# Transposed probability tiles as one stream in runs of four, and value products three units behind, in the last attention stage of a decoder trunk

## The chip, the cores and the metric

The kernel runs on one core of a Trainium2 chip. The metric is the device time of one execution in microseconds (us); lower is better. Five engines work side by side, each through its own list of instructions in order: PE (TensorE, the matrix engine, whose weight loads are shown as PEld), DVE (VectorE), ACT (ScalarE), POOL (GpSimd) and SP (which issues DMA). They wait for each other by semaphores, which the program sets by hand.

## The reference, cut to what matters

A hybrid decoder layer over 1024 tokens: one input projection, then three mixers (differential attention, banded attention with sinks, and native sparse attention, "nsa"), an output projection, and a final norm. The change touches the selected-block branch and the window branch of the nsa mixer. For each of 8 heads both compute

```
for branch in (window of 512 keys, chosen blocks of the full causal range):
    s = q k^T * scale - slope * distance          (masked)
    p = softmax(s)
    o_branch = p v
o = gate0 * o_cmp + gate1 * o_selected + gate2 * o_window
```

## The kernel before

The kernel has five phases one after the other. The change is in the fourth, `nsa_phase`. It cuts the work into `UN` = 128 units: 8 heads (`HU` = 16 units each), in a head first the window branch and then the full branch, and in a branch the eight query tiles of 128 rows in the order `QT_ORDER` = 7, 3, 6, 2, 5, 1, 4, 0. A unit's probabilities fill 128 rows and one column tile of 128 keys per entry of `tiles[n]`. The tile counts of a head's units 0 to 15 are 5, 4, 5, 3, 5, 2, 5, 1 (window) and 8, 4, 7, 3, 6, 2, 5, 1 (full), so 66 tiles.

Each unit n goes through a chain of steps. The names in brackets are those by which the text speaks of them:

1. PE forms the scores into one of two PSUM buffers (`scores(n)`, lines 1817 and 1818).
2. DVE adds the distance bias and finds the maximum (the bias of n, `add_bias(n)`, line 1705).
3. ACT takes the exponential in place in `n_probs`, of which there are `PS` = 4 buffers (the exponential of n, `exponentials(n)`, line 1636).
4. PE transposes each tile of 128x128 into `n_turned`, of which there are `TS` = 3 buffers of one PSUM bank, four tiles wide (`turn(n)`, line 708).
5. ACT copies a transposed run out of PSUM as float16 (the high part, `high_part(n)`, line 1646).
6. DVE computes what the rounding left and writes it as float16 (the low part, `low_part(n)`, line 1714); this frees the PSUM buffer.
7. PE multiplies high and low part by the values, three matmuls a tile (`values(n)`, lines 716 and 718).

After eight units DVE scales the branch's output and POOL adds it to the result (the write-out, `write_out`, lines 1721 to 1726).

`softmax_chunks` cuts each unit's tiles into runs of at most four, never across units: a unit of 5 tiles has a run of 4 and a run of 1. Each head has 24 runs, the stage 192.

The order of work is written out by hand, and each engine keeps to it:

- ACT: exponential of n+1, then the high parts of n.
- DVE: bias of n+2, then the low parts of n; at n % 8 == 2 the write-out follows.
- PE: scores(n+2), turn(n), values(n-2).

Three slices of the output weights (`SPLIT_AT`, units 72, 88 and 100) and three key stacks (units 1, 58 and 66) are converted on ACT in between, behind the high parts of their unit. The key stacks also take a DVE operation behind the low parts.

Of the kernel before, what the change touches and what calls it, by code (L numbers as in the profile page):

```python
# [28 lines left out]
ALU = mybir.AluOpType  # L29
ACT = mybir.ActivationFunctionType  # L30
# [6 lines left out]
NT = S // P  # L37
HD = 64
# [5 lines left out]
PSCALE = 2.0 ** 14  # L44
# [652 lines left out]
def softmax_chunks(tiles_of_unit):  # L697
    runs = [chunks_of(t) for t in tiles_of_unit]
    before = [0]
    for r in runs:  # L700
        before.append(before[-1] + len(r))
    return runs, before


def transpose_run(pe, nc, dst, src, run, first, ident):
    for j, kt in enumerate(run):
        c = (kt - first) * P
        mm = nc.tensor.transpose(dst[:, j, :], src[:, c:c + P], ident[:, :])  # L708
    return mm


def values_run(nc, out, ph, pl, run, v_of_tile, opens, closes, parts=2):
    for j, kt in enumerate(run):
        v = v_of_tile(kt)
        for part in range(parts):
            nc.tensor.matmul(out, ph[:, j, :], v[:, part, :], start=(opens and j == 0 and part == 0), stop=False)
        for part in range(parts - 1):
            mm = nc.tensor.matmul(out, pl[:, j, :], v[:, part, :], start=False,
                                  stop=(closes and j == len(run) - 1 and part == parts - 2))
    return mm  # L720


def diff_phase(nc, sig, feat_dram, gate_dram, w_feat, xh, xl, ring, stacks, va, ya, yr, ident, bias, bias_in, dist_full,
# [809 lines left out]
def nsa_phase(nc, feat_dram, gate_dram, stacks, vbs, vw, ya, yr, ident, vscale, glog, unsel, keys_high, keys_low, raw, wl, gates,  # L1533
              lam_size, w_out, bf, bw, win_in, subln):
    HU = 2 * NT
    UN = C_H * HU
    tiles = []
    for n in range(UN):
        qt = QT_ORDER[n % NT]
        tiles.append(list(range(max(qt - 4, 0), qt + 1)) if n % HU < NT else list(range(qt + 1)))  # L1540
    runs, before = softmax_chunks(tiles)
    AHEAD = 2
    PS, TS, GS = 4, 3, 6
    GU = RC * HU
    SLABS = 3
    MASKED = [qt for qt in QT_ORDER if qt >= SEL_T]
# [5 lines left out]
    with ExitStack() as ctx:  # L1552
# [66 lines left out]
        @block.scalar  # L1619
        def _(act):  # L1620
            def stack(j):
                act.wait_ge(raw_in[j % 2], 32 * ((j + 1) // 2))
                if j >= 2:
                    act.wait_ge(scored, GU - NT if j % 2 == 0 else GU)
                nc.scalar.copy(kh[j % 2], raw[:, j % 2, :]).then_inc(stack_high, 1)

            def split(s):
                act.wait_ge(w_loaded, 16 * (2 + s + 1))
                act.wait_ge(scored, GU if s < 2 else 6 * HU)
                nc.scalar.copy(stacks[:, 2 * s:2 * s + 2, :], raw[:, :, :]).then_inc(w_high, 1)  # L1630

            def exponentials(n):
                w = len(tiles[n]) * P
                hb, qt = n // NT, QT_ORDER[n % NT]
                act.wait_ge(biased, n + 1)
                nc.scalar.activation(pr[:, n % PS, 0:w], pr[:, n % PS, 0:w], ACT.Exp, scale=-1.0,  # L1636
                                     bias=nmax[:, hb % 4, qt:qt + 1], accum_out=sums[:, hb % 4, qt:qt + 1]).then_inc(exped, 1)

            def high_part(n):
                for i, run in enumerate(runs[n]):  # L1640
                    g = before[n] + i
                    act.wait_ge(turned, g + 1)
                    if g >= GS:
                        act.wait_ge(valued, g + 1 - GS)
                    k = len(run)
                    nc.scalar.activation(pth[:, g % GS, 0:k, :], tp[g % TS][:, 0:k, :], ACT.Copy,  # L1646
                                         scale=PSCALE).then_inc(t_high, 1)

            exponentials(0)
            for n in range(UN):  # L1650
                if n + 1 < UN:
                    exponentials(n + 1)
                high_part(n)
                if n == 1:
                    stack(1)
                if key_stack_at(n):
                    stack(key_stack_at(n))
                if n in SPLIT_AT:
                    split(SPLIT_AT.index(n))

        @block.vector
        def _(dve):
# [29 lines left out]
            def add_bias(n):  # L1692
                w = len(tiles[n]) * P
                at = score_layout(len(tiles[n]))[0]
                h, br, qt = place(n)
                if n == 0:
                    dve.wait_ge(win_in, 16)
                if n >= PS:
                    dve.wait_ge(turned, before[n + 1 - PS])
                dve.wait_ge(scored, n + 1)  # L1700
                b = bw[:, CW - w:CW] if br == 0 else bf[:, S - w:S]
                if br == 1 and qt >= SEL_T:
                    dve.wait_ge(masked, SEL_T * (h // RC) + MASKED.index(qt) + 1)
                    b = mb[:, MASK_COLS[qt - SEL_T][0]:MASK_COLS[qt - SEL_T][1]]
                nc.vector.tensor_tensor_reduce(out=pr[:, n % PS, 0:w], in0=sc[n % 2][:, at:at + w], in1=b,  # L1705
                                               scale=-slope8(h), scalar=BIG, op0=ALU.add, op1=ALU.min,
                                               accum_out=nmax[:, n // NT % 4, qt:qt + 1]).then_inc(biased, 1)

            def low_part(n):
                for i, run in enumerate(runs[n]):  # L1710
                    g = before[n] + i
                    dve.wait_ge(t_high, g + 1)
                    k = len(run)
                    nc.vector.scalar_tensor_tensor(out=ptl[:, g % GS, 0:k, :], in0=tp[g % TS][:, 0:k, :], scalar=PSCALE,  # L1714
                                                   in1=pth[:, g % GS, 0:k, :], op0=ALU.mult,
                                                   op1=ALU.subtract).then_inc(t_low, 1)

            def write_out(hb):
                h, br = hb // 2, hb % 2
                s = sums[:, hb % 4, :]  # L1720
                ch.link(nc.vector.reciprocal(s, s))
                ch.link(nc.vector.tensor_tensor(s.unsqueeze(2), s.unsqueeze(2), gate_of(h, 2 - br), ALU.mult))
                dve.wait_ge(valued, before[NT * (hb + 1)])
# [79 lines left out]
        def _(pe):  # L1803
# [16 lines left out]

            def turn(n):
                pe.wait_ge(exped, n + 1)
                for i, run in enumerate(runs[n]):
                    g = before[n] + i
                    if g >= TS:
                        pe.wait_ge(t_low, g + 1 - TS)
                    transpose_run(pe, nc, tp[g % TS], pr[:, n % PS, :], run, tiles[n][0], ident).then_inc(turned, 1)

            def values(n):
                h, br, qt = place(n)  # L1830
                hb = n // NT
                g_of = h // RC
                if n % NT == 0 and hb >= 2:
                    pe.wait_ge(headed, hb - 1)
                for i, run in enumerate(runs[n]):
                    g = before[n] + i
                    pe.wait_ge(t_low, g + 1)
                    values_run(nc, ov[hb % 2][:, HD * qt:HD * (qt + 1)], pth[:, g % GS], ptl[:, g % GS], run,
                               lambda kt: vbs[:, kt, KV + g_of, :, :] if br == 1 else vw[:, kt, g_of, :, :],
                               i == 0, i == len(runs[n]) - 1).then_inc(valued, 1)  # L1840
# [12 lines left out]

def out_phase(nc, x, gate_dram, final_row, out, stacks, ya, yr, ident, raw, wl, gates):
# [303 lines left out]
```

## Time and profile before

| | us |
|---|---|
| median of 3 runs | 852.61 |
| lowest and highest | 850.64, 853.04 |
| the profiled execution | 855.04 |
| its span (first to last instruction in the profile) | 853.2 |
| of it the stage of the change, 531 to 747 us | 216 |

The profiled execution is 2.43 us above the median, and 1.84 us of its time lie outside its span. Engines are given with busy time; the trace has a start and a duration for each instruction. Two instructions of one engine overlap in the trace by their start-up and drain, so the time that one occupies its engine is best read from its start to the start of the next.

### The profile page before, as it was taken

The page shows a single profiled execution, that of the slowest core. Times are in us where ns is not written, and L with a number is a line of the kernel's source. Part 1 is how long each engine was busy: PE and PEld are TensorE (multiplying, and loading weights), DVE is VectorE, ACT ScalarE, POOL GpSimd, SP SyncE. Part 2 cuts the span into 40 slices and gives each one's busy share as a digit, 9 for nine tenths or more (in the row PEclk, how much of TensorE's full clock was granted, in tenths as well). Part 3 has the DMA queues.
Part 4 walks back from the last instruction along what each step waited for, and adds up shares of the span by engine and source line. Part 5 has one row for each costly group of instructions (what it writes and reads, how often), then busy time and mean ns, then how long its engine had stood idle before and what let it go on. Part 6 is the DMA issues. An engine that isn't in the chain of part 4 may idle for free. (4 is left out here: it accounts for less than half of the span.)

```text
span 853.2 us, 16051 instructions
## 1 busy us (share of the span) xinstructions
PE 770.1 (90%) x6224; PEld 658.4 (77%) x6224; DVE 569.4 (67%) x1333; ACT 424.3 (50%) x964; POOL 125.7 (15%) x69
## 2 busy tenths in 40 slices
PE   4899999898898989877989998889998989889996
PEld 4799988676677767666868887778887888778885
DVE  6962111046889998838746987999998889823332
ACT  5631111132656565636743331868888988721221
POOL 0000000020000000002115422333031342132220
PEclk9999999999999999869999998999999999979998
DMA  7211124334242422144135331400001111034421
GB/s 298 105 66 59 38 99 131 103 99 135 62 116 67 133 71 66 50 111 130 40 92 159 100 88 52 112 2 3 2 2 51 51 51 51 3 122 148 147 99 50
DMA packets 31644, 71.82 MB, mean 84 GB/s; under 512 B 5072, under 2 KB 13648, under 8 KB 30544
## 3 DMA queue, kind: packets, MB, share of 16 engines
q1 hardware_dynamic: 31568, 70.78, 27.2%
q8 instruction: 50, 0.82, 0.4%
q14 instruction: 26, 0.21, 0.1%
HBM read 54.52 MB, written 16.25 MB: 83 GB/s over the span
## 5 line engine op out<-in xcount | busy, mean ns | idle before, releaser
L1636 ACT ACTIVATE n_probs<-n_probs,n_negated_max 128x640 f32<-128x640 f32 (+7 forms) x128 | 94.2, 736 | 36.2 <-DVE n_negated_max L1705 36.1
L1714 DVE SCALAR_TENSOR_TENSOR n_probsT_low<-n_turned,n_probsT_high 128x512 f16<-128x512 f32 (+3 forms) x192 | 94.3, 519 | 14.8 <-ACT n_probsT_high L1646 12.7
L708 PE MATMUL n_turned<-identity,n_probs 128*128 128x128 f32 x528 | 82.0, 279 | 12.0 <-ACT n_probs L1636 8.4
L1646 ACT ACTIVATE n_probsT_high<-n_turned 128x512 f16<-128x512 f32 (+3 forms) x192 | 80.1, 452 | 2.4 <-PE n_turned L708 1.6
L1817 PE MATMUL n_scores<-w_and_keys_high,stacks 128*128 128x256 f32 (+2 forms) x192 | 75.6, 394 | 5.3 <-DVE n_negated_max L1705 4.0
L708 PEld LDWEIGHTS n_turned<-identity,n_probs 128*128 128x128 f32 x528 | 59.7, 142 | 25.5 <-ACT n_probs L1636 23.9
L1818 PE MATMUL n_scores<-w_and_keys_low,stacks 128*128 128x256 f32 (+2 forms) x192 | 62.2, 334 | 0.0
L622 PE MATMUL nat<-stacks,xT_high 128*128 128x256 f32 (+1 forms) x192 | 56.0, 292 | 2.5 <-issue 2.2
L623 PE MATMUL nat<-stacks,xT_high 128*128 128x256 f32 (+1 forms) x192 | 55.2, 287 | 0.0
L624 PE MATMUL nat<-stacks,xT_low 128*128 128x256 f32 (+1 forms) x192 | 55.1, 287 | 0.0
L2013 PE MATMUL o_acc<-stacks,o_yT_high 128*128 128x512 f32 x128 | 51.8, 405 | 2.7 <-POOL o_yT_low L1986 2.7
L837 ACT ACTIVATE a_probsT_high<-a_turned 128x512 f16<-128x512 f32 (+3 forms) x48 | 21.8, 489 | 62.6 <-PE a_turned L708 62.6
L180 PE MATMUL a_projected<-xT_high,w_and_keys_high 128*128 128x512 f32 x128 | 51.9, 406 | 0.7 <-ACT staged L189 0.7
L181 PE MATMUL a_projected<-xT_low,w_and_keys_high 128*128 128x512 f32 x128 | 51.4, 402 | 0.0
L182 PE MATMUL a_projected<-xT_high,w_and_keys_low 128*128 128x512 f32 x128 | 51.1, 399 | 0.0
L2015 PE MATMUL o_acc<-stacks,o_yT_low 128*128 128x512 f32 x128 | 50.9, 398 | 0.0
L2014 PE MATMUL o_acc<-w_out_low,o_yT_high 128*128 128x512 f32 x128 | 50.9, 397 | 0.0
L164 POOL TENSOR_TENSOR w_and_keys_low<-w_raw,w_and_keys_high 128x1024 fp32r<-128x1024 f32 x7 | 17.5, 2499 | 221.5 <-ACT w_and_keys_high L149 221.2
L827 ACT ACTIVATE branches_b_c<-branches_b_c,a_negated_max 128x1024 f32<-128x1024 f32 (+7 forms) x64 | 49.4, 775 | 0.8 <-DVE a_negated_max L895 0.8
L895 DVE CUSTOM_DVE_ANT_0 branches_b_c<-a_scores,bias_full 128x1024 f32<-128x1024 f32 (+7 forms) x64 | 47.0, 752 | 1.0 <-PE a_scores L970 0.7
L1961 DVE TENSOR_TENSOR o_residual<-o_acc,o_residual 128x512 f32<-128x512 f32 x16 | 11.1, 691 | 52.9 <-PE o_acc L2015 52.9
L637 PE MATMUL x_transposed<-xT_high,w_and_keys_high 128*128 128x512 f32 x112 | 44.0, 393 | 0.0
(258 smaller groups left out, 2184.9 us busy)
## 6 DMA issues: line engine op xcount, KB each, us to landing
w_raw<-in_w_feat SPq DMA_DIRECT2D x23, 512.0 KB, 4.1
features<-staged SPq DMA_DIRECT2D x30, 256.0 KB, 2.6
a_raw<-features SPq DMA_DIRECT2D x36, 128.0 KB, 2.7
s_raw<-features SPq DMA_DIRECT2D x18, 256.0 KB, 4.2
branches_b_c<-in_x SPq DMA_DIRECT2D x8, 512.0 KB, 6.2
silu_gates<-staged SPq DMA_DIRECT2D x16, 256.0 KB, 2.0
gatesT<-silu_gates SPq DMA_DIRECT2D x8, 512.0 KB, 5.2
keys_and_w_out_raw<-in_w_out SPq DMA_DIRECT2D x4, 1024.0 KB, 4.9
```

The lines of the kernel that those rows point to most:

```text
L180: self.nc.tensor.matmul(bank[:, :], a, self.xh[:, k, cols], start=(k == 0), stop=False)
L181: self.nc.tensor.matmul(bank[:, :], a, self.xl[:, k, cols], start=False, stop=False)
L622: nc.tensor.matmul(nat[n % 4][:, 0:cols], xh[:, k, part], a[:, k, 0:cols], start=(k == 0), stop=False)
L623: nc.tensor.matmul(nat[n % 4][:, 0:cols], xh[:, k, part], b[:, k, 0:cols], start=False, stop=False)
L624: mm = nc.tensor.matmul(nat[n % 4][:, 0:cols], xl[:, k, part], a[:, k, 0:cols], start=False, stop=(k == KT - 1))
L708: mm = nc.tensor.transpose(dst[:, j, :], src[:, c:c + P], ident[:, :])
L1636: nc.scalar.activation(pr[:, n % PS, 0:w], pr[:, n % PS, 0:w], ACT.Exp, scale=-1.0, bias=nmax[:, hb % 4, qt:qt + 1], accum_out=sums[:, hb ...
L1646: nc.scalar.activation(pth[:, g % GS, 0:k, :], tp[g % TS][:, 0:k, :], ACT.Copy, scale=PSCALE).then_inc(t_high, 1)
L1714: nc.vector.scalar_tensor_tensor(out=ptl[:, g % GS, 0:k, :], in0=tp[g % TS][:, 0:k, :], scalar=PSCALE, in1=pth[:, g % GS, 0:k, :], op0=ALU ...
L1817: nc.tensor.matmul(out, q, kh[br][:, keys], start=True, stop=False)
L1818: mm = nc.tensor.matmul(out, q, kl[br][:, keys], start=False, stop=True)
L2013: nc.tensor.matmul(acc[n % 4][:, :], yh[:, i % 2, k, :], wh[:, k, cols], start=(k == 0), stop=False)
```

## The change

The class `TileRuns` replaces the cut by unit. It numbers all 528 tiles of the stage in one stream and cuts it every four tiles, whatever unit they are of: 132 runs, each of which fills its PSUM bank. A unit owns pieces of runs (`pieces[n]`; 220 in all): PE transposes its piece into its slots and signals only when the fourth slot is filled. The high and low parts of a run are issued at the unit in which the run ends (`ended_by(n)`), always 512 columns wide. Since 66 tiles are not a multiple of four, even and odd heads (counted from 0) are cut differently. The number of runs that end in units 0 to 15 is

```
even head: 1 1 1 1 1 1 1 0   2 1 2 1 1 1 1 0
odd head:  1 1 2 0 2 0 1 1   2 1 1 1 2 0 1 1
```

A unit's values can now need a run that ends one unit later (80 units), or two later (8 units: the seventh unit of a branch of 5 tiles, followed by a unit of 1 tile). PE multiplies values(n-3) instead of values(n-2), the write-out moves to n % 8 == 3, and the buffers of high and low parts grow from `GS` = 6 to 8. The bias of n+2 overwrites the probabilities of n-2, and so waits for the whole of the last run that has a tile of n-2.

```diff
+class TileRuns:
+    def __init__(self, tiles_of_unit):
+        self.first = [0]
+        for t in tiles_of_unit:
+            self.first.append(self.first[-1] + len(t))
+        self.pieces, self.pieces_before, self.pieces_at_end = [], [0], {}
+        for n, t in enumerate(tiles_of_unit):
+            own, at = [], 0
+            while at < len(t):
+                run, slot = divmod(self.first[n] + at, 4)
+                k = min(4 - slot, len(t) - at)
+                own.append((run, slot, t[at:at + k]))
+                at += k
+            ...
+    def ended_by(self, n):
+        return range(self.first[n] // 4, self.first[n + 1] // 4)
+    def up_to(self, n):
+        return (self.first[n + 1] - 1) // 4 + 1
...
-    runs, before = softmax_chunks(tiles)
-    AHEAD = 2
-    PS, TS, GS = 4, 3, 6
+    runs = TileRuns(tiles)
+    AHEAD, LAG = 2, 3
+    PS, TS, GS = 4, 3, 8
...
             def high_part(n):
-                for i, run in enumerate(runs[n]):
-                    g = before[n] + i
+                for g in runs.ended_by(n):
                     act.wait_ge(turned, g + 1)
                     if g >= GS:
-                        act.wait_ge(valued, g + 1 - GS)
-                    k = len(run)
-                    nc.scalar.activation(pth[:, g % GS, 0:k, :], tp[g % TS][:, 0:k, :], ACT.Copy,
+                        act.wait_ge(valued, runs.pieces_at_end[g - GS])
+                    nc.scalar.activation(pth[:, g % GS, :, :], tp[g % TS][:, :, :], ACT.Copy,
                                          scale=PSCALE).then_inc(t_high, 1)
...
                 if n >= PS:
-                    dve.wait_ge(turned, before[n + 1 - PS])
+                    dve.wait_ge(turned, runs.up_to(n - PS))
...
             def low_part(n):
-                for i, run in enumerate(runs[n]):
-                    g = before[n] + i
+                for g in runs.ended_by(n):
                     dve.wait_ge(t_high, g + 1)
...
-                if n % NT == 2 and n > NT:
+                if n % NT == LAG and n > NT:
                     write_out(n // NT - 1)
...
             def turn(n):
                 pe.wait_ge(exped, n + 1)
-                for i, run in enumerate(runs[n]):
-                    g = before[n] + i
-                    if g >= TS:
+                for g, slot, run in runs.pieces[n]:
+                    if slot == 0 and g >= TS:
                         pe.wait_ge(t_low, g + 1 - TS)
...
-                if n >= 2:
-                    values(n - 2)
-            values(UN - 2)
-            values(UN - 1)
+                if n >= LAG:
+                    values(n - LAG)
+            for n in range(UN - LAG, UN):
+                values(n)
```

How this moves the instructions is shown at two places. The first is DVE in the third head (head 2, an even one), from the first write-out of the head on. `bias_window`, `n_bias_chosen` and `bias_full` mark a bias step (ISA, its second row reads out the maximum), `n_probsT_low` a low part; 128x640 is a unit of 5 tiles. Before, from the bias of the head's unit 5 to that of its unit 8:

```order
L1705 ISA n_probs,n_negated_max<-n_scores,bias_window 128x256
L1705 ISA n_negated_max 128x1
L1714 SCALAR_TENSOR_TENSOR n_probsT_low<-n_turned,n_probsT_high 128x384
L1705 ISA n_probs,n_negated_max<-n_scores,bias_window 128x640
L1705 ISA n_negated_max 128x1
L1714 SCALAR_TENSOR_TENSOR n_probsT_low<-n_turned,n_probsT_high 128x512
L1714 SCALAR_TENSOR_TENSOR n_probsT_low<-n_turned,n_probsT_high 128x128
L1705 ISA n_probs,n_negated_max<-n_scores,bias_window 128x128
L1705 ISA n_negated_max 128x1
L1714 SCALAR_TENSOR_TENSOR n_probsT_low<-n_turned,n_probsT_high 128x256
L1705 ISA n_probs,n_negated_max<-n_scores,n_bias_chosen 128x1024
```

With the change, from the low part of unit 3 to the same bias:

```order
L1740 SCALAR_TENSOR_TENSOR n_probsT_low<-n_turned,n_probsT_high 128x512
L1747 RECIPROCAL n_sums<-n_sums 128x8
L1748 TENSOR_TENSOR n_sums<-n_sums,gate_logits 128x8
L1752 TENSOR_TENSOR n_out<-n_outp,n_sums 128x512
L1733 ISA n_probs,n_negated_max<-n_scores,bias_window 128x640
L1733 ISA n_negated_max 128x1
L1740 SCALAR_TENSOR_TENSOR n_probsT_low<-n_turned,n_probsT_high 128x512
L1733 ISA n_probs,n_negated_max<-n_scores,bias_window 128x128
L1733 ISA n_negated_max 128x1
L1740 SCALAR_TENSOR_TENSOR n_probsT_low<-n_turned,n_probsT_high 128x512
L1733 ISA n_probs,n_negated_max<-n_scores,n_bias_chosen 128x1024
```

Each unit has one low part of 512 columns, where it had 384, 512 and 128, or 256 columns, and the write-out now stands behind the low part of unit 3 instead of in front of the bias of unit 5. The second place is ACT in the window branch of the fourth head (head 3, an odd one), with exponentials (`n_probs,n_sums`) and high parts (`n_probsT_high`). Before, from the high parts of its unit 0 on:

```order
L1646 ACTIVATE n_probsT_high<-n_turned 128x512
L1646 ACTIVATE n_probsT_high<-n_turned 128x128
L1636 ACTIVATE n_probs,n_sums<-n_probs,n_negated_max 128x640
L1646 ACTIVATE n_probsT_high<-n_turned 128x512
L1636 ACTIVATE n_probs,n_sums<-n_probs,n_negated_max 128x384
L1646 ACTIVATE n_probsT_high<-n_turned 128x512
L1646 ACTIVATE n_probsT_high<-n_turned 128x128
L1636 ACTIVATE n_probs,n_sums<-n_probs,n_negated_max 128x640
L1646 ACTIVATE n_probsT_high<-n_turned 128x384
```

With the change, from the exponential of its unit 2 on:

```order
L1666 ACTIVATE n_probs,n_sums<-n_probs,n_negated_max 128x640
L1674 ACTIVATE n_probsT_high<-n_turned 128x512
L1666 ACTIVATE n_probs,n_sums<-n_probs,n_negated_max 128x384
L1674 ACTIVATE n_probsT_high<-n_turned 128x512 x2
L1666 ACTIVATE n_probs,n_sums<-n_probs,n_negated_max 128x640
L1666 ACTIVATE n_probs,n_sums<-n_probs,n_negated_max 128x256
L1674 ACTIVATE n_probsT_high<-n_turned 128x512 x2
L1666 ACTIVATE n_probs,n_sums<-n_probs,n_negated_max 128x640
```

Units 2 and 4 have two full runs each, units 3 and 5 none, so that here two exponentials stand behind one another.

## Rows read from the trace of the kernel before

**Rows 1.** The page: busy time, share of the span and instructions of each engine.
```profile
PE 770.1 (90%) x6224; PEld 658.4 (77%) x6224; DVE 569.4 (67%) x1333; ACT 424.3 (50%) x964; POOL 125.7 (15%) x69
```

**Rows 2.** Busy time by stretch: the stage, then one head between two write-outs.
```profile
531.00:747.00 216.00, 196.86 (x2509) 176.19 (x2510) 194.81 (x520) 179.11 (x455) 58.32 (x31) 0.98 0.12 34
...
594.71:619.03 24.32, 23.66 (x313) 21.42 (x313) 23.01 (x62) 21.20 (x57) 2.56 (x2) 1.00 0.01 3
```

**Rows 3.** Who waited for whom in 531 to 745 us: total, times, longest.
```profile
ACT n_probs L1636 <- DVE n_negated_max L1705: 36.1, 47, 7.6
...
DVE n_probsT_low L1714 <- ACT n_probsT_high L1646: 12.7, 25, 2.0
...
DVE n_probs L1705 <- PE n_scores L1818: 2.3, 2, 1.9
```

**Rows 4.** Groups by shape in 531 to 745 us: busy us, mean ns | idle before.
```profile
L1714 DVE SCALAR_TENSOR_TENSOR n_probsT_low<-n_turned,n_probsT_high 128x512 f16<-128x512 f32 x88 | 59.9, 688 | 9.7 <-ACT n_probsT_high L1646 9.0
...
L1714 DVE SCALAR_TENSOR_TENSOR n_probsT_low<-n_turned,n_probsT_high 128x128 f16<-128x128 f32 x56 | 15.7, 282 | 0.5
```

**Rows 5.** Timeline of DVE behind a write-out: start, duration, line, step [wait].
```profile
594.27 0.19 DVE L1721 RECIPROCAL n_sums<-n_sums 128x8 f32<-128x8 f32 x1
...
595.32 0.41 DVE L1705 CUSTOM_DVE_ANT_0 n_probs<-n_scores,bias_window 128x256 f32<-128x256 f32 x1
...
595.65 0.55 DVE L1714 SCALAR_TENSOR_TENSOR n_probsT_low<-n_turned,n_probsT_high 128x384 f16<-128x384 f32 x1
596.12 0.81 DVE L1705 CUSTOM_DVE_ANT_0 n_probs<-n_scores,bias_window 128x640 f32<-128x640 f32 x1
596.86 0.08 DVE L1705 DVE_READ_ACCUMULATOR2_ANT n_negated_max<- 128x1 f32 x1
596.89 0.89 DVE L1714 SCALAR_TENSOR_TENSOR n_probsT_low<-n_turned,n_probsT_high 128x512 f16<-128x512 f32 x2
597.69 0.28 DVE L1705 CUSTOM_DVE_ANT_0 n_probs<-n_scores,bias_window 128x128 f32<-128x128 f32 x1
597.90 0.08 DVE L1705 DVE_READ_ACCUMULATOR2_ANT n_negated_max<- 128x1 f32 x1
598.20 0.42 DVE L1714 SCALAR_TENSOR_TENSOR n_probsT_low<-n_turned,n_probsT_high 128x256 f16<-128x256 f32 x1 [0.22 <-ACT n_probsT_high L1646]
598.55 1.21 DVE L1705 CUSTOM_DVE_ANT_0 n_probs<-n_scores,n_bias_chosen 128x1024 f32<-128x1024 f32 x1
```

**Rows 6.** Timeline of ACT over the same stretch.
```profile
595.77 0.51 ACT L1636 ACTIVATE n_probs<-n_probs,n_negated_max 128x256 f32<-128x256 f32 x1 [0.89 <-DVE n_negated_max L1705]
...
596.28 0.74 ACT L1646 ACTIVATE n_probsT_high<-n_turned 128x512 f16<-128x512 f32 x2
596.98 0.83 ACT L1636 ACTIVATE n_probs<-n_probs,n_negated_max 128x640 f32<-128x640 f32 x1
...
597.81 0.36 ACT L1646 ACTIVATE n_probsT_high<-n_turned 128x256 f16<-128x256 f32 x1
```

**Rows 7.** A full run's hand-over from ACT to DVE at the head's end.
```profile
614.38 0.74 ACT L1646 ACTIVATE n_probsT_high<-n_turned 128x512 f16<-128x512 f32 x2
...
614.99 0.89 DVE L1714 SCALAR_TENSOR_TENSOR n_probsT_low<-n_turned,n_probsT_high 128x512 f16<-128x512 f32 x2 [0.42 <-ACT n_probsT_high L1646]
```

**Rows 8.** An output weight slice on ACT (unit 72), and DVE behind it.
```profile
653.92 1.90 ACT L1630 CAST stacks<-keys_and_w_out_raw 128x2048 fp32r<-128x2048 f32 x1
...
657.37 0.69 DVE L1714 SCALAR_TENSOR_TENSOR n_probsT_low<-n_turned,n_probsT_high 128x512 f16<-128x512 f32 x1 [2.03 <-ACT n_probsT_high L1646]
```

**Rows 9.** Timeline of PE: scores of 8 tiles, turn and values of 5.
```profile
597.00 0.50 PE L1817 MATMUL n_scores<-w_and_keys_high,stacks 128*128 128x512 f32 x1
...
598.04 0.71 PE L708 MATMUL n_turned<-identity,n_probs 128*128 128x128 f32 x5
598.58 0.22 PE L716 MATMUL n_outp<-values_window,n_probsT_high 128*128 128x64 f16 x2
...
599.02 0.48 PE L1817 MATMUL n_scores<-w_and_keys_high,stacks 128*128 128x512 f32 x1
```

More of the change, by code:

```diff
@@ L720, in values_run @@
     return mm
+class TileRuns:
[11 more added lines that the diff above has]
+                at += k
+            self.pieces.append(own)
+            self.pieces_before.append(self.pieces_before[-1] + len(own))
+            for i, (run, _, _) in enumerate(own):
+                self.pieces_at_end[run] = self.pieces_before[n] + i + 1
+    def ended_by(self, n):
+        return range(self.first[n] // 4, self.first[n + 1] // 4)
+    def up_to(self, n):
+        return (self.first[n + 1] - 1) // 4 + 1
 def diff_phase(nc, sig, feat_dram, gate_dram, w_feat, xh, xl, ring, stacks, va, ya, yr, ident, bias, bias_in, dist_full,
@@ L1709, in low_part @@
             def low_part(n):
-                for i, run in enumerate(runs[n]):
-                    g = before[n] + i
+                for g in runs.ended_by(n):
                     dve.wait_ge(t_high, g + 1)
-                    k = len(run)
-                    nc.vector.scalar_tensor_tensor(out=ptl[:, g % GS, 0:k, :], in0=tp[g % TS][:, 0:k, :], scalar=PSCALE,
-                                                   in1=pth[:, g % GS, 0:k, :], op0=ALU.mult,
+                    nc.vector.scalar_tensor_tensor(out=ptl[:, g % GS, :, :], in0=tp[g % TS][:, :, :], scalar=PSCALE,
+                                                   in1=pth[:, g % GS, :, :], op0=ALU.mult,
                                                    op1=ALU.subtract).then_inc(t_low, 1)
@@ L1722, in write_out @@
                 ch.link(nc.vector.tensor_tensor(s.unsqueeze(2), s.unsqueeze(2), gate_of(h, 2 - br), ALU.mult))
-                dve.wait_ge(valued, before[NT * (hb + 1)])
+                dve.wait_ge(valued, runs.pieces_before[NT * (hb + 1)])
                 if hb >= 2:
@@ L1822, in turn @@
                 pe.wait_ge(exped, n + 1)
-                for i, run in enumerate(runs[n]):
-                    g = before[n] + i
-                    if g >= TS:
+                for g, slot, run in runs.pieces[n]:
+                    if slot == 0 and g >= TS:
                         pe.wait_ge(t_low, g + 1 - TS)
-                    transpose_run(pe, nc, tp[g % TS], pr[:, n % PS, :], run, tiles[n][0], ident).then_inc(turned, 1)
+                    mm = transpose_run(pe, nc, tp[g % TS][:, slot:slot + len(run), :], pr[:, n % PS, :], run, tiles[n][0], ident)
+                    if slot + len(run) == 4:
+                        mm.then_inc(turned, 1)
             def values(n):
@@ L1834, in values @@
                     pe.wait_ge(headed, hb - 1)
-                for i, run in enumerate(runs[n]):
-                    g = before[n] + i
+                for i, (g, slot, run) in enumerate(runs.pieces[n]):
                     pe.wait_ge(t_low, g + 1)
-                    values_run(nc, ov[hb % 2][:, HD * qt:HD * (qt + 1)], pth[:, g % GS], ptl[:, g % GS], run,
+                    part = slice(slot, slot + len(run))
+                    values_run(nc, ov[hb % 2][:, HD * qt:HD * (qt + 1)], pth[:, g % GS, part, :], ptl[:, g % GS, part, :], run,
                                lambda kt: vbs[:, kt, KV + g_of, :, :] if br == 1 else vw[:, kt, g_of, :, :],
-                               i == 0, i == len(runs[n]) - 1).then_inc(valued, 1)
+                               i == 0, i == len(runs.pieces[n]) - 1).then_inc(valued, 1)
             scores(0)
```

## The prediction, made blind

> **What bounds the kernel now.** I read the page's busy shares first: PE is busy for 90% of the span [rows 1], but the change touches one stage, so the shares of that stage decide. There PE, DVE and ACT are busy for 197, 195 and 179 of 216 us [rows 2]: no engine is free by a wide margin. The list of waits says who holds whom: DVE waits 12.7 us for ACT's high parts in 25 places, and only 2.3 us for scores of PE; ACT waits 36.1 us for DVE's maxima [rows 3]. PE's busy time counts drains that overlap, and DVE hardly ever waits for it. So DVE, with what ACT makes it wait, sets the pace. One quiet head shows it: 24.32 us from write-out to write-out, DVE busy 23.01, idle 1.31 [rows 2].
>
> The timelines show why DVE waits at all. DVE runs bias(n+2), low(n); ACT runs exponential(n+1), high(n). Thus the low part of n needs a high part that stands behind an exponential, which itself needs the bias of n+1. In rows 5 and 6 the bias of the 5-tile unit 6 ends its issue at 596.86, its exponential starts at 596.98, the high part of unit 5 at 597.81, and DVE takes its low part at 598.20, having finished the short bias of unit 7 (128 columns) at 597.90 [rows 5, 6]. That is the reader's pattern: a long exponential on ACT against a short bias on DVE.
>
> **What a step occupies**, start to next start. DVE, bias of 1, 2, 5 tiles: 0.21, 0.33, 0.74 us, so B(k) = 0.075 + 0.133k. Low part of 3, 4 and 1, and 2 tiles: 0.47, 0.80, 0.35, so L(k) = 0.07 + 0.135k a run; a full run is 0.61 [rows 5]. The write-out takes 595.32 − 594.27 = 1.05 [rows 5]. ACT, exponential of 2 and 5 tiles: 0.51 and 0.83, so X(k) = 0.30 + 0.106k; bias end to exponential 0.12 [rows 5, 6]. A full high part's start to its low part: 614.99 − 614.38 = 0.61 (I step with 0.60) [rows 7]; one of 2 tiles 0.39 [rows 5, 6], so 0.17 + 0.107k. ACT is free again after two high parts of 4 and 1 tiles in 0.70 to 0.76 [rows 6, 7]; I take 0.50 for a full one.
>
> **Removed: 60 high and 60 low parts** (192 runs to 132). The tiles are the same 528, so DVE loses 60 fixed parts of 0.07: **−4.2 us**, or with the rounded step −3.9, 0.49 a head. By durations it would look like more: 688 ns for four tiles and 282 for one leave 147 ns fixed [rows 4], 8.8 us in all, but consecutive steps overlap by that difference. ACT loses some 9 us, which by itself is worth nothing: it waits 36 us already [rows 3]. The Trainium skill (Perfetto Trace Analysis, Optimizing Scalar/DVE Operations) puts DVE's fixed part at about 125 ns for PSUM; with it the saving would be 7.5 us. The same section says that where these engines aren't saturated but leave bubbles on others, smaller instructions can finish sooner; that is ACT's place here, and it speaks against this change.
>
> **Moved: the wait of each low part.** For a unit with DVE between bias(n+1) and low(n) the wait is
>
> wait(n) = 0.12 + X(n+1) + first high part of n − [lows issued at n−1 + B(n+2)], if positive.
>
> Two things in it change. Odd units had a first run of 1 to 3 tiles (0.28 to 0.49); now 0.60. The low parts in front were 0.80 for a 5-tile unit; now 0.61, and 0 behind a unit in which no run ends. I carried this step by step through a head, from bias(1) to bias(17), with ACT not starting before it is free.
>
> - Before: waits of 0.50, 0.29, 0.31, 0.12, 0.11, 0.31, 0.23 at units 0, 1, 5, 7, 8, 9, 13 and 0.02 elsewhere, sum 1.89; the write-out ahead of unit 3 and 11 covers 0.26 and 0.12 there. Head: 24.55. The trace has 24.32 [rows 2], so the working is 0.23 high; it finds the traced 0.22 of unit 5 [rows 5] as 0.31 and the 0.42 of unit 0 [rows 7] as 0.50.
> - After, even head: 0.09, 0.35, 0.57, 0.70, 0.28, 0.09, 0.70 at units 0, 1, 3, 5, 9, 11, 13, and 0.50 in front of bias(10) (below), sum 3.28. Example, unit 5: 0.12 + 0.81 + 0.60 − (0.61 + 0.21) = 0.7. Head: 25.77.
> - After, odd head: 0.13 in front of bias(2), then 0.57, 0.23, 0.64, 0.06, 0.70, 0.37, 0.09 at 0, 1, 7, 9, 11, 14, 15, sum 2.79; the moved write-out covers 0.48 of unit 4. Head: 24.58.
>
> The mean is 25.18 against 24.55: +0.63 a head, the saved 0.49 included. Eight heads: **+5.0 us**.
>
> **Added: a wait of the bias for the last run of n−2.** Eight units end two units later. At unit 8 of an even head bias(10) needs the first two transposes of unit 8: exponential 1.15 after bias(8), then about 0.45 on PE, 1.7 in all, against 1.22 of DVE work: the 0.50 above. Behind it stand low(8) and all later work of DVE; since low(8) would have waited 0.43 anyway, most of it is no loss. At all other units the run is complete in time.
>
> **Moved: values(n−3).** Where a run ends one unit late, values(n−3) needs the low part of n−2, which values(n−2) needed before: nothing is lost. The eight double cases need low(n−1): PE stands some 0.8 us, and behind it scores and the next turn. The nearest rows give scores of 8 tiles in 1.04, a turn of 5 in 0.54 and values of 5 in 0.44 [rows 9]; in the even head they fit in front of the next bias by 0.4, in the odd head they come 0.1 to 0.4 late. Four odd heads: **+1.3 us**, with 0 and 2.6 as ends. PE otherwise gets big and small steps mixed, which I put at nothing: the cover is that DVE waits for scores only 2.3 us now [rows 3], and if it were gone the 2.6 stands for it. The stream's longer last run costs **+0.3** in the drain.
>
> **One-off work that covers the new waits.** The weight slice at unit 100 keeps ACT 1.90 us, and now makes DVE wait 2.03 instead of 0.23 at such a place [rows 8]. With the write-out moved behind unit 3, it stands in the same place as this slice (head 6, unit 4) and covers it: **−1.6**. The slices at 72 and 88 stay exposed. The key stacks' DVE work at units 58 and 66 and the sum of squares at unit 12 now stand in front of new waits of 0.70, 0.57 and 0.70: together **−1.6** (ends 0 and −2.0).
>
> **Sum:** +5.0 + 1.3 + 0.3 − 1.6 − 1.6 = **+3.4 us**. The profiled execution is 855.04 and would become 858.4; the median of the runs, 852.61, becomes **856.0**. GS of 8, the start of the stage and the other stages cost nothing.
>
> **The rivals.**
> *Grouping pays (faster).* DVE is the pace-setter, 60 low parts go, and the idle time of a head stays at 1.31: 852.6 − 3.9 = 848.7. For it: DVE's share of 95% in the quiet head [rows 2], and ACT's 9 us less. It decides at an idle time of 1.8 us a head; above that the change loses. Against it: ACT's shorter work doesn't come ahead of the exponential on which the wait rests.
> *They cancel.* The waits grow by the 0.49 that the work falls, because my stepping puts each of them 0.08 too high or the moved write-out covers more: 852.6.
> *The hand-overs across units bind (slower still).* The wait for turned and the late values(n−3) hold PE and with it the scores, and no cover works: 5.0 + 2.6 + 0.3 = +7.9, 860.5. Against it: PE's 2.3 us of blame now.
> That the change doesn't do what it says is excluded by the order of instructions.
>
> **How the numbers follow.** Forecast (waits outgrow the saving, 856.0, its own range 853 to 860) 0.50; grouping pays 0.23; cancel 0.17; hand-overs 0.10. About 0.3%, 2.6 us, is what a measurement of this kernel can tell from no change; above 855.2 lie 0.37 of the forecast and the last rival, below 850.0 the first rival, between them the rest. Faster 0.23, same 0.30, slower 0.47. Signs of both kinds hold much of the chance, so the range goes from 848 to 861.
>
> **What would show it.** In the profile after: 132 low parts of 688 ns; DVE's busy time in the stage down by about 4; DVE's wait for high parts up from 12.7 to above 20; the even head longer than the odd by about 1 us; waits of 0.4 to 0.7 at units 3, 5, 13 (even), 0, 7, 11 (odd); a wait of some 0.5 for turned tiles in front of bias(10) of even heads; the long wait at the slice of unit 100 gone. The prediction is wrong if high parts wait for PE's turns instead, or if the waits stay near 13 us: then the first rival holds.

## The result

The change makes the kernel slower. In the first comparison the median went from 852.83 to 860.57 us (4 runs each), ratio 1.0088, 95% interval 1.0054 to 1.0123. A second comparison with more runs gave 858.86 against 851.99 us, ratio 1.0079 (1.0055 to 1.0103), so +6.9 us. The forecast was 856.0 us, +3.4, with a range of 848 to 861; its own range, without those of its rivals, was 853 to 860.

The page of the changed kernel, as [rows 1]: busy time, share and instructions of each engine.

```profile
PE 769.8 (90%) x6224; PEld 657.7 (77%) x6224; DVE 568.3 (66%) x1273; ACT 420.5 (49%) x904; POOL 125.6 (15%) x69
```

Sixty instructions fewer on DVE and on ACT, and the same matmuls. Busy time by stretch, as [rows 2]: the stage (in a window 5 us longer than before's), and the even head between the same two write-outs.

```profile
531.00:752.00 221.00, 195.54 (x2507) 173.75 (x2504) 190.53 (x460) 173.91 (x395) 58.29 (x31) 0.98 0.12 34
...
598.74:624.04 25.30, 23.10 (x305) 20.69 (x303) 22.36 (x54) 19.69 (x46) 2.55 (x2) 1.00 0.01 3
```

The second row is the one to read: DVE is busy for 22.36 us in this head, 0.65 less than before, and the head takes 25.30 us, 0.98 more. DVE's idle time in it went from 1.31 to 2.94. The write-out has moved by a unit, so the two windows do not hold the same low parts; the section on the prediction measures a head between the same bias steps. The list of waits of the stage, as [rows 3]: total, times, longest.

```profile
ACT n_probs L1666 <- DVE n_negated_max L1733: 43.9, 55, 7.5
DVE n_probsT_low L1740 <- ACT n_probsT_high L1674: 18.8, 31, 1.8
...
PE n_scores L1843 <- DVE n_negated_max L1733: 9.5, 18, 1.6
...
DVE n_probs L1733 <- PE n_turned L708: 3.5, 8, 0.6
...
PE n_turned L708 <- DVE n_probsT_low L1740: 2.1, 6, 0.5
```

DVE's wait for high parts grew from 12.7 to 18.8 us, and 3.5 us in 8 places are new, for turned tiles. The one group of low parts that is left, as [rows 4]:

```profile
L1740 DVE SCALAR_TENSOR_TENSOR n_probsT_low<-n_turned,n_probsT_high 128x512 f16<-128x512 f32 x132 | 88.6, 687 | 19.8 <-ACT n_probsT_high L1674 18.8
```

Now the same place of the same head as in [rows 5, 6], first DVE, then ACT (start, duration, step, wait).

```profile
600.09 0.68 DVE L1740 SCALAR_TENSOR_TENSOR n_probsT_low<-n_turned,n_probsT_high 128x512 f16<-128x512 f32 x1
600.69 0.28 DVE L1733 CUSTOM_DVE_ANT_0 n_probs<-n_scores,bias_window 128x128 f32<-128x128 f32 x1
600.89 0.08 DVE L1733 DVE_READ_ACCUMULATOR2_ANT n_negated_max<- 128x1 f32 x1
601.64 0.69 DVE L1740 SCALAR_TENSOR_TENSOR n_probsT_low<-n_turned,n_probsT_high 128x512 f16<-128x512 f32 x1 [0.66 <-ACT n_probsT_high L1674]
...
604.60 0.08 DVE L1733 DVE_READ_ACCUMULATOR2_ANT n_negated_max<- 128x1 f32 x1
605.28 1.09 DVE L1733 CUSTOM_DVE_ANT_0 n_probs<-n_scores,n_bias_chosen 128x896 f32<-128x896 f32 x1 [0.60 <-PE n_turned L708]
```

```profile
600.20 0.83 ACT L1666 ACTIVATE n_probs<-n_probs,n_negated_max 128x640 f32<-128x640 f32 x1 [1.57 <-DVE n_negated_max L1733]
...
601.03 0.58 ACT L1674 ACTIVATE n_probsT_high<-n_turned 128x512 f16<-128x512 f32 x1
601.51 0.39 ACT L1666 ACTIVATE n_probs<-n_probs,n_negated_max 128x128 f32<-128x128 f32 x1
```

The exponential of unit 6 still takes from 600.20 to 601.03. Before, a high part of 2 tiles followed and DVE got it 0.39 us later; now one of 4 tiles follows and takes 0.61. DVE in turn comes earlier, with one low part of 0.60 instead of 0.80 in front. Both differences add up to the step from 0.22 to 0.66 us at unit 5. The last row on DVE is the new wait: bias(10) stands for the first two transposes of unit 8.

### The profile page after: what moved, and what is told of

The parts are those of the page before. It is cut to its first block and busy times, and to the rows that moved or that the text cites. A ratio compares the mean times of both kernels' runs of the same rounds, so it can differ in the third digit from the quotient of the medians.

```text
span 858.1 us, 15782 instructions
## 1 busy us (share of the span) xinstructions
PE 769.8 (90%) x6224; PEld 657.7 (77%) x6224; DVE 568.3 (66%) x1273; ACT 420.5 (49%) x904; POOL 125.6 (15%) x69
## 5 line engine op out<-in xcount | busy, mean ns | idle before, releaser
L1740 DVE SCALAR_TENSOR_TENSOR n_probsT_low<-n_turned,n_probsT_high 128x512 f16<-128x512 f32 x132 | 88.6, 687 | 19.8 <-ACT n_probsT_high L1674 18.8
L1674 ACT ACTIVATE n_probsT_high<-n_turned 128x512 f16<-128x512 f32 x132 | 74.4, 583 | 1.2 <-PE n_turned L708 1.0
L1843 PEld LDWEIGHTS n_scores<-w_and_keys_high,stacks 128*128 128x128 f32 x192 | 37.1, 193 | 16.0 <-DVE n_negated_max L1733 11.0
```

What stands on the lines that cost most here:

```text
L1674: nc.scalar.activation(pth[:, g % GS, :, :], tp[g % TS][:, :, :], ACT.Copy, scale=PSCALE).then_inc(t_high, 1)
L1740: nc.vector.scalar_tensor_tensor(out=ptl[:, g % GS, :, :], in0=tp[g % TS][:, :, :], scalar=PSCALE, in1=pth[:, g % GS, :, :], op0=ALU.mult, ...
L1843: nc.tensor.matmul(out, q, kh[br][:, keys], start=True, stop=False)
```

## The experiments

All times are medians, compared with those of the kernel before on the same chip. Theory A is that of the prediction: full-width high parts behind a long exponential, and the work that covers such waits. Theory B: the hand-overs of runs across units. Theory C: the shift of values and write-out by one unit.

**The changed kernel and the kernel before once more.**

> The changed kernel once more, with more runs, to size its loss. Its trace has the stage 4 us longer than that of before and the two heads 1.0 and 0.6 us longer each, so 5 to 7 us from the heads; the first comparison gave +7.5 with 4.6 to 10.5. Theory A: +5 to +7 us.

858.86 us, +6.9 (+4.7 to +8.8). The even head above takes 25.30 us again. Not all stretches agree as well: head 0 is 0.65 us longer than in the first trace and head 1 0.61. The granted clock was 0.73 in 539 to 545 us and 0.72 in 569 to 575 us here, where the first trace has 1.00.

> The kernel before against itself, as a control and for a second trace of it: within 2 us. Its first trace starts the stage 1 to 2 us earlier than all others and has a slower output phase; if that was this one execution, the second trace starts the stage near 533 us like the others.

851.99 against 851.99 us, ratio 0.9993 (0.9973 to 1.0013). The same head takes 24.34 us. The stage, from the first bias to the last write-out, takes 210.0 us here and 210.5 in the first trace of before; in the two traces of the changed kernel 215.9 and 214.7. Where the stage starts varies from 531.2 to 537.3 us over the traces of all kernels, without order, so the lengths of heads are a finer measure than spans. They need a look at the clock too. One stretch of the first trace of before, between the write-outs of head 1, takes 13.35 us where the second trace and the same stretch of head 7 take 12.81. DVE waits there 0.45 us for scores that it does not wait for in the second trace. The granted clock (third number from the end) in 569 to 575 us, first trace and second; the second, which runs 2.8 us later, has 1.00 all through these heads. 1.00 is the upper of the clock's two levels, 2.4 GHz, and 0.72 a mean of both.

```profile
569.00:575.00 6.00, 6.00 (x64) 5.70 (x63) 5.26 (x16) 4.25 (x13) 4.39 (x2) 0.72 0.01 1
```

```profile
569.00:575.00 6.00, 4.37 (x55) 3.61 (x55) 5.85 (x19) 3.90 (x12) 1.55 (x2) 1.00 0.00 1
```

That the first profiled execution of before stood 2.4 us above the median lies outside the stage: from the last write-out to the end it took 4.4 us more than the second. The two phases, first trace and second:

```profile
742.46:853.20 110.74, 98.72 (x463) 81.59 (x459) 35.77 (x54) 23.98 (x42) 23.08 (x17) 0.93 0.33 110
```

```profile
744.82:851.20 106.38, 96.42 (x464) 80.34 (x460) 36.93 (x54) 24.17 (x42) 23.64 (x17) 0.98 0.35 114
```

The lower clock goes with it but need not be the whole cause: in the first trace of the changed kernel this phase took 109.6 us at 0.97, in the second 107.5 at 0.95.

**The shift alone, runs cut as before.**

```diff
-    PS, TS, GS = 4, 3, 6
+    AHEAD, LAG = 2, 3
+    PS, TS, GS = 4, 3, 8
...
-                if n % NT == 2 and n > NT:
+                if n % NT == LAG and n > NT:
...
-                if n >= 2:
-                    values(n - 2)
+                if n >= LAG:
+                    values(n - LAG)
...
```

> Runs cut by unit as before; only values(n-3), the write-out at n % 8 == 3 and GS of 8 are taken from the change. Theory A (full-width runs wait behind long exponentials on ACT; the shift by itself only moves the cover of the write-out): the same as before to +3 us, since the write-out no longer covers the waits of 0.26 and 0.12 us ahead of units 3 and 11, 0.38 a head and 3.0 in all. Theory B (runs that cross units, with their hand-overs, cost the time): 0. Theory C (the three-unit shift of values and write-out costs it): +5 us or more of the measured +7.7.

855.29 against 852.04 us, ratio 1.0045 (1.0029 to 1.0061): +3.3, a little above theory A's upper end of 3; the interval, 2.5 to 5.2 us, leaves theory C's 5 just inside. In the trace the head goes from 24.32 to 24.75 us, and 0.42 a head would be 3.4 in eight. The stage as a whole grew by only 1.3 (210.0 to 211.3), since the weight slice at unit 100 and the key stacks came under the moved write-out: the slice's stretch fell from 14.54 to 13.39 us. The trace shows which wait came out from under the write-out: the low part of unit 3, which now stands in front of it.

```profile
620.83 0.56 DVE L1714 SCALAR_TENSOR_TENSOR n_probsT_low<-n_turned,n_probsT_high 128x384 f16<-128x384 f32 x1 [0.23 <-ACT n_probsT_high L1646]
621.74 0.69 DVE L1726 TENSOR_TENSOR n_out<-n_outp,n_sums 128x512 f32<-128x512 f32 x1
```

**The stream with the write-out back in its old place.**

```diff
-                if n % NT == LAG and n > NT:
+                if n % NT == 2 and n > NT:
```

> The changed kernel with the write-out back at n % 8 == 2, so that it stands in front of the low parts of units 3 and 11 again. Theory A: it covers waits of 0.53 and 0.1 us (even heads) and 0.6 us (odd heads, unit 11), and uncovers 0.48 of unit 4 in odd heads: 3 us faster than the changed kernel, +4 to +5 us against before. Theory B: no more than 1 us from the changed kernel. Theory C: most of the loss is gone, within 2 us of before.

856.14 us, ratio 1.0052 (1.0026 to 1.0077): +4.4 by the ratio, 2.7 us less than the changed kernel by the medians. The two intervals overlap (+2.2 to +6.6 and +4.7 to +8.8), so the traces have to size the step. From the second write-out to the sixth, two heads, the changed kernel takes 50.74 us and this one 49.77, so the moved write-out costs the stream 0.97 a pair of heads, 3.9 in all. Against it, the slice at unit 100 is exposed again (its stretch is 14.98 us, in the changed kernel 14.03 and 13.89), and so are the key stacks: the stage takes 214.0 us, 0.7 and 1.9 less than in the two traces of the changed kernel. So what the move costs in all lies between 0.7 and 3.3 us over the two cuts, and these experiments do not narrow it further; the rest of the loss, some 4 us or more, goes to the cut of the runs. Theory C as it was meant, values three units behind, is not needed for either.

**One dose of the suspected cause in the kernel before.** Only ACT's copies get wider; the added columns are not used.

```diff
-                    k = len(run)
+                    k = 4 if i == 0 and n >= HU else len(run)
                     nc.scalar.activation(pth[:, g % GS, 0:k, :], tp[g % TS][:, 0:k, :], ACT.Copy,
```

> The kernel before with one dose of the suspected cause: from the second head on, the first high part of every unit is 512 columns wide on ACT, also where the unit has only 1 to 3 tiles; low parts, turns and values are as before (the added columns are not used). Theory A (the wider first high part, behind the next exponential, is what DVE waits for): the waits at units 5, 7 and 13 grow by 0.22, 0.32 and 0.22 us, 0.7 to 1.0 a head, so +5 to +7 us over seven heads, with DVE's own work unchanged. Theory B (hand-overs across units): 0, since nothing crosses and ACT has 36 us of idle time.

859.81 us (855.06 to 860.23), ratio 1.0072 (1.0046 to 1.0098): +6.1 by the ratio, as theory A has it, and clear of theory B's nothing. In the trace a head grows by 0.63 us (24.34 to 24.97 between the write-outs of the even head), a little under the 0.7 to 1.0 expected; seven heads make 4.4, within the interval of the runs (3.9 to 8.4). No run crosses a unit here. Of the list of waits, ACT for DVE's maxima and DVE for high parts (12.7 us before):

```profile
ACT n_probs L1636 <- DVE n_negated_max L1705: 34.5, 46, 7.5
DVE n_probsT_low L1714 <- ACT n_probsT_high L1646: 18.3, 39, 2.2
```

At unit 5 the low part of 256 columns, which had waited 0.22 us [rows 5], waits 0.43:

```profile
599.17 0.42 DVE L1714 SCALAR_TENSOR_TENSOR n_probsT_low<-n_turned,n_probsT_high 128x256 f16<-128x256 f32 x1 [0.43 <-ACT n_probsT_high L1646]
```

**The changed kernel without the wait for turned tiles.**

```diff
-    PS, TS, GS = 4, 3, 8
+    PS, TS, GS = 5, 3, 7
```

> The changed kernel with five buffers of probabilities instead of four (and GS of 7 to make room), so that the bias of n+2 no longer overwrites those of n-2 and the waits for turned tiles (0.60 us at unit 8 of even, 0.28 at unit 0 of odd heads) go. Theory A: low(8) and low(0) then wait 0.4 and 0.2 longer for their high parts; at most 1.5 us faster than the changed kernel. Theory B: 3.5 us or more faster, as the waits are worth their length.

(GS of 7 makes room for the fifth buffer of probabilities.) 858.14 against 852.20 us, ratio 1.0070 (1.0044 to 1.0096). The changed kernel's is 1.0079: at most a few tenths of a per cent are in it. In the traces a pair of heads takes 50.50 us instead of 50.74, 1.0 us in four pairs, as theory A has it. The waits list shows why; DVE's row for turned tiles is gone, and its wait for high parts has grown by 3.2 us, nearly the 3.5 that went.

```profile
DVE n_probsT_low L1740 <- ACT n_probsT_high L1674: 22.0, 37, 2.0
```

**Low parts one unit later, in both cuts.**

```diff
-                low_part(n)
+                if n >= 1:
+                    low_part(n - 1)
```

(values and write-out move with it: n-4 and n % 8 == 4 in the stream, n-3 and n % 8 == 3 in the old cut, which also has GS of 8)

> The changed kernel with the low parts one unit later on DVE (behind the bias of n+2 come the low parts of n-1) and values(n-4). The runs, the pieces and the waits for turned tiles stay. Theory A: DVE finds the high parts ready, its waits for ACT fall from 18.8 us to under 5, and the stage is 12 to 17 us shorter than in the changed kernel: 5 to 9 us faster than before. Theory B: the waits for turned tiles and for late pieces stay, so at most 5 us come back: +3 us or more against before.

> The kernel before (runs cut by unit) with the low parts one unit later on DVE, values(n-3), the write-out at n % 8 == 3, GS of 8. If the three PSUM buffers of a run hold as long as needed, its 12.7 us of waits for ACT go and it is 8 to 11 us faster than before. But three short runs are only one and a half to two units here: turn(n) has to wait for low parts that now stand one unit later, and I expect this to take most of it back: -4 to +6 us against before. If it is as fast as the stream with late low parts, the stream is worth nothing by itself.

864.05 us, ratio 1.0146 (1.0119 to 1.0174), and 873.62 us, ratio 1.0257 (1.0238 to 1.0275). My expectation of a gain in the stream failed, and the old cut lost 21.6 us where I expected −4 to +6. The step that I expected did happen: in the stream DVE's wait for high parts is down to 1.5 us. But a low part also frees its PSUM buffer, and so PE waits in front of its turns, its scores come late, and DVE waits for those.

```profile
PE n_turned L708 <- DVE n_probsT_low L1740: 18.9, 23, 2.0
DVE n_probs L1733 <- PE n_scores L1846: 15.2, 22, 2.5
ACT n_probsT_high L1674 <- PE n_turned L708: 14.9, 25, 1.6
```

The stream is 9.6 us faster than the old cut under this load. Its full runs make three PSUM buffers last for more units, which would explain it, but the two also differ in where values and write-out stand, so this is argued and not shown. In the kernel before nothing asks for such a gain: its turns waited for a low part once, 0.2 us.

**Exponentials and high parts in pairs on ACT, in both cuts.**

```diff
+                if n % 2 == 1:
+                    high_part(n)
                 if n + 1 < UN:
                     exponentials(n + 1)
-                high_part(n)
+                if n % 2 == 0:
+                    high_part(n)
```

> The changed kernel with one move on ACT: at odd units the high parts come before the next exponential, so that ACT's order is exponential 2k, exponential 2k+1, high 2k, high 2k+1. Nothing else changes; runs still cross units. Theory A (a full-width high part stands behind the long exponential of the next even unit): DVE's waits at units 3, 5, 11, 13 (even heads) and 7, 11 (odd heads) go, its waits for ACT fall from 18.8 to under 8 us, and it is 8 to 14 us faster than the changed kernel, 2 to 7 faster than before. Theory B (hand-overs across units): at most 3 us faster than the changed kernel, since the waits for turned tiles and the late pieces stay.

> The kernel before with the same move on ACT. Theory A: its waits at units 1, 5, 7, 9, 13 (0.1 to 0.3 us each) go, those of units 0 and 8 and the three slices stay: 4 to 8 us faster than before. With the waits gone in both, the stream should then be worth its shorter DVE work, 3.9 us, less its waits for turned tiles (0.6 and 0.28 us in each pair of heads, 3.5 us): the two within 3 us of each other. Theory B: the stream with pairs is 5 us or more behind this one.

858.06 us, ratio 1.0060 (1.0041 to 1.0080), and 877.55 us, ratio 1.0298 (1.0264 to 1.0332). I had expected both to be faster than before, by 2 to 7 and 4 to 8 us, so both expectations failed, and neither theory foresaw it. In the stream DVE's wait for high parts fell only from 18.8 to 15.4 us. The long exponential in front of a high part is also the time in which PE turns that unit; behind a short one ACT waits for the turn, and DVE for ACT. The kernel before with pairs:

```profile
ACT n_probsT_high L1646 <- PE n_turned L708: 32.1, 65, 0.9
...
DVE n_probsT_low L1717 <- ACT n_probsT_high L1646: 26.4, 39, 1.1
```

Before, ACT waited for a turn 1.1 us in all in the second trace. So these two runs don't tell A from B; they say that ACT's order was doing two jobs.

**The changed kernel with two units of lag.**

```diff
-    AHEAD, LAG = 2, 3
+    AHEAD, LAG = 2, 2
```

> The changed kernel with values(n-2) and the write-out at n % 8 == 2. Theory A: values now need low parts that DVE issues in the same or the last unit in 10 of 16 units, and PE waits in front of the next scores; but the write-out covers unit 3 again. Between the stream with the write-out alone moved back (+4.4) and 8 us more than it: +5 to +12 against before. Theory C (the third unit of lag itself costs time): faster than +4.

865.36 us, ratio 1.0162 (1.0133 to 1.0191): +13, a little over my upper end of 12. PE now stands in front of its values, and all behind it are late:

```profile
PE n_outp L716 <- DVE n_probsT_low L1740: 24.2, 42, 1.9
```

Against the stream with three units of lag and the same write-out (856.14 us) that is 9 us: the stream needs the third unit. No run here changes the lag alone in the old cut, but with lag and write-out both moved it loses only 3.3 us, so the lag can cost little by itself.

**The kernel before with the weight slices under the write-out.** This follows from the unit 100 of the changed kernel, where the slice had become nearly free.

```diff
-    SPLIT_AT = (GU + 8, GU + 24, 6 * HU + 4)
+    SPLIT_AT = (GU + 11, GU + 27, 6 * HU + 3)
```

> The kernel before with the three weight slices one unit behind a write-out on ACT (units 75, 91 and 99 instead of 72, 88 and 100), where ACT has about 1 us of idle time behind DVE's write-out. Cover theory: each of the three waits of 2 us shrinks to about 1, so 2 to 4 us faster than before. If what hid the slice of unit 100 in the changed kernel was something else: no change.

847.98 against 852.20 us, ratio 0.9948 (0.9932 to 0.9964): 4.4 us faster than before by the ratio, a little more than the 2 to 4 expected, and the fastest kernel of this study. The first slice and the low part behind it, as [rows 8]:

```profile
659.30 1.89 ACT L1630 CAST stacks<-keys_and_w_out_raw 128x2048 fp32r<-128x2048 f32 x1
...
662.21 1.02 DVE L1714 SCALAR_TENSOR_TENSOR n_probsT_low<-n_turned,n_probsT_high 128x512 f16<-128x512 f32 x2 [0.59 <-ACT n_probsT_high L1646]
```

DVE's wait at a slice is 0.59 us, where it was 2.03, of which 0.23 stood there anyway. The three stretches with a slice shrink by 3.4 us together, and the stage by as much (210.0 to 206.6). A stream with this edit was not tried; nor was a fourth PSUM buffer for the turned tiles, for which there is no bank.

## Why the prediction held, and where it was off

- **The number.** The 860.57 of the first comparison lies above the forecast's own range and on the number of the last rival, 860.5; the 858.86 of the second lies inside. That both are within 848 to 861 owes something to the width of that range. The rival's mechanism did not come with its number: DVE's wait for scores is 2.5 us, where it was 2.3, and taking away the waits for turned tiles brought back about 1 us.
- **DVE sets the pace, and its waits for ACT decide.** Right. In the even head DVE's work fell by 0.65 us and its idle time rose by 1.63.
- **Removed work, 0.49 us a head.** Over two heads (573.30 to 624.04 us after, 569.84 to 619.03 before) DVE's busy time fell from 46.14 to 45.23, by 0.91, with 0.98 forecast. Counting by start to start was right: by durations it would have been 2.2. With the 125 ns of the Trainium skill (Perfetto Trace Analysis, Optimizing Scalar/DVE Operations) it would have been 1.9, an estimate that the measured 0.91 overrules.
- **Waits of single units.** Forecast for the even head 0.57, 0.70, 0.50 in front of bias(10), 0.70 at unit 13; in the trace 0.53, 0.66, 0.60 and 0.66 (the second and the third stand in the rows above). For the odd head 0.64 at unit 7 and 0.70 at unit 11; in the trace 0.58 and 0.64. The trace counts a wait from the end of the 0.08 us that read out the maximum; the forecast's stepping counts these 0.08 as idle, so in its measure the even head has 0.61, 0.75, 0.68 and 0.74. (Its example for unit 5 takes an exponential of 5 tiles as 0.81 where its own rows give 0.83; with 0.83 it comes still nearer.) Two in the odd head were off: 0.36 in front of bias(2), with 0.13 forecast, and 0.34 at unit 0, with 0.57. The low part of unit 7 in head 3, and that of unit 11 in head 1, on DVE:

```profile
629.86 0.69 DVE L1740 SCALAR_TENSOR_TENSOR n_probsT_low<-n_turned,n_probsT_high 128x512 f16<-128x512 f32 x1 [0.58 <-ACT n_probsT_high L1674]
```

```profile
585.67 0.69 DVE L1740 SCALAR_TENSOR_TENSOR n_probsT_low<-n_turned,n_probsT_high 128x512 f16<-128x512 f32 x1 [0.64 <-ACT n_probsT_high L1674]
```

- **The even head was undersized, and the term for PE came to nothing.** The forecast stepped a head from bias(1) to bias(17). The even head between these two steps, before and with the change:

```profile
588.61 0.68 DVE L1705 CUSTOM_DVE_ANT_0 n_probs<-n_scores,bias_window 128x512 f32<-128x512 f32 x1
...
612.94 0.68 DVE L1705 CUSTOM_DVE_ANT_0 n_probs<-n_scores,bias_window 128x512 f32<-128x512 f32 x1
```

```profile
591.20 0.68 DVE L1733 CUSTOM_DVE_ANT_0 n_probs<-n_scores,bias_window 128x512 f32<-128x512 f32 x1
...
617.36 0.68 DVE L1733 CUSTOM_DVE_ANT_0 n_probs<-n_scores,bias_window 128x512 f32<-128x512 f32 x1
```

That is 24.33 and 26.16 us, +1.83, where +1.22 was forecast. In the forecast's measure its waits sum to 3.77 us against 3.28: 0.68 instead of 0.50 in front of bias(10), 0.45 instead of 0.35 at unit 1, 0.21 instead of 0.09 at unit 11, and 0.15 in front of bias(12), which the forecast did not have; unit 9 gave 0.19 back. The odd head 1 grew by 0.24 (26.81 in the second trace of before, 27.05 with the change), where +0.03 was forecast and +0.33 for PE on top. So a pair grew by 2.07, and four pairs by 8.3 us against 6.3 forecast: 2.4 more in the even heads, 0.5 less in the odd ones, where most of the 1.3 for PE did not appear. The stretch between the write-outs confirms the pair: 48.67 us in the second trace of before and 50.74 with the change.
- **The wait for turned tiles displaces another.** Right, and shown: without it about a tenth of a per cent came back.
- **The moved write-out** was in the sum, but hidden in the heads' totals and named only as a cover of other work. In the heads it costs 3.4 us in the old cut and 3.9 in the stream, part of which comes back as the covers of the next item. It deserved a term of its own.
- **One-off covers, −1.6 and −1.6.** Right in size. The stretches between write-outs with the key stacks changed by −0.03 and −0.16 us, where those without grew by 0.61 and 0.51: −0.64 and −0.67. The stretch with the sum of squares, up to the first write-out of head 1, shrank by 0.6 where its like in head 2 stayed the same. Together that is −1.9. The slices at 72 and 88, which were to stay exposed, gave another 0.3 and 0.2. The slice of unit 100 on ACT, and DVE's low part behind it, which waits 0.92 us against 0.66 without a slice, where it had been 1.95 and 0.22:

```profile
704.34 1.90 ACT L1660 CAST stacks<-keys_and_w_out_raw 128x2048 fp32r<-128x2048 f32 x1
706.15 0.83 ACT L1666 ACTIVATE n_probs<-n_probs,n_negated_max 128x640 f32<-128x640 f32 x1
```

```profile
707.58 0.69 DVE L1740 SCALAR_TENSOR_TENSOR n_probsT_low<-n_turned,n_probsT_high 128x512 f16<-128x512 f32 x1 [0.92 <-ACT n_probsT_high L1674]
```

- **Of the signs**, the 132 low parts of 687 ns, the wait in front of bias(10) and the end of the long wait at unit 100 came as named. DVE's wait for high parts rose to 18.8 and 18.2 us in the two traces, not above 20, and the even head is 1.6 us longer than the odd one by what each gained, not 1.
- **The rival of grouping** would have needed an idle time under 1.8 us a head; it was 2.94 in the even head and 2.57 in the odd one. Of the two statements of the Trainium skill (Perfetto Trace Analysis, Optimizing Scalar/DVE Operations) it is the second that ruled here, that on engines which aren't saturated smaller instructions can let work finish sooner: the copies made wider in the kernel before cost 6 us by themselves.
- **Open.** The lengths of the stage (+4.2 and +5.9 us in the two pairs of traces) lie below the +6.9 of the runs, whose interval begins at 4.7. Each pair has a disturbed stretch of 0.5 us or more in it; undisturbed heads and the drain, which grew by 0.27 with 0.3 forecast, add up to some +4.6 against the forecast's +3.4. Whether something outside the stage makes up the rest, the traces do not show.

## What to carry to other kernels

When an engine paces a loop and waits for another, price an edit by what stands between the two at each place, not by the instructions it removes: here 60 fewer on each engine came with a loss of 7 us, for the most part because the first result of a step came later. Look where occasional work on the pacing engine (a write-out) stands against the waits, and put occasional work of the engine that it waits for beside it. An order that seems to cause a wait may also cover another one; late low parts and paired exponentials each went after one wait and made another, in the old cut a much larger one.

## What was not expected of the hardware

The speeds of the steps held no surprise: a full low part took 687 or 688 ns and a weight slice 1.89 or 1.90 us in the kernels of both cuts. The start of the stage moved by up to 6 us between executions of kernels whose code before it is the same, more than the effect of most edits here; lengths within the stage were steady to some 0.02 us, except where the granted clock fell: three heads, with a mean clock of 0.72 or 0.73 in 6 us of them, were 0.5 to 0.65 us longer.
